# Two transformer-like blocks on one core: the forget gates' pipeline in the first block, and the last gate with the final norm's weight

## The chip, the cores and the metric

The kernel runs on one core of one Trainium2 chip. The core has TensorE (PE: matrix products; PEld: loading its weights), VectorE (DVE), ScalarE (ACT), GpSimd (POOL) and SyncE (SP, which here only issues DMA transfers). Each engine works through its own instructions in order; they meet through semaphores. The metric is the device time of one execution in microseconds; lower is better.

## The reference, cut to what matters

256 tokens of 1024 features go through two blocks. The first has a gated linear recurrence in two directions (HGRN), a spatial gating unit and a layer of 16 experts; the second has gated linear attention, a convolution and a last gate, and a final norm. The change touches the HGRN's forget gates and the end of the second block:

```python
def hgrn_forget(z, lb):
    f = lb + (1 - lb) * jax.nn.sigmoid(z.astype(jnp.float32))
    return jnp.log(f), 1 - f

def hgrn_final_state(k, logf, v):
    b = jnp.cumsum(logf.astype(jnp.float32), axis=1)
    w = k.astype(jnp.float32) * jnp.exp(b[:, -1:] - b)
    return jnp.einsum('bthk,bthv->bhkv', w, v.astype(jnp.float32))
...
        ple_gate = jax.nn.sigmoid(jnp.einsum('bsd,de->bse', rms_norm(x, norm_ple_g[i]), w_ple_gate[i]))
        x = x + ple_gate * jnp.einsum('bsq,qd->bsd', p[i], w_ple_proj[i])
    return rms_norm(x, norm_final_g)
```

The state of 256 context tokens (`hgrn_final_state`) is needed before the 256 tokens proper are scanned, so the gates are computed for 512 tokens at once: for two directions d and four heads h, eight gates in all.

## The kernel before, in words

Everything is kept with features on the 128 partitions and tokens along the row. All instructions are written out by hand, engine by engine, in five functions (`sync`, `scalar`, `vector`, `gpsimd`, `tensor`); the order in each function is the order of that engine's queue, and every `wait_ge` names the event that is waited for.

**Weights.** The dense weights come in tiles of 1 MB. A tile is used in two parts, for more precision from fast products: `hi(n)` on ScalarE (L503 to L508) makes the rounded part `whi`, `lo(n)` on VectorE (L942 to L945) the remainder `wslot_r`; TensorE takes three products for each block of 128 rows (`mm3`, L1660 to L1682). Tiles 0 and 1 are the two halves of q (`Q`), 2 and 3 the forward gates (`F`), 4 and 5 the backward gates (`B`), 6 and 7 the values (`V`). `hi` of tile n waits until tile n - 3 has been used, since there are three buffers for rounded parts.

**Sigmoids.** A product result is clamped from below on VectorE (`clamp`, L969, reads the accumulator bank and so frees it), then ScalarE takes Exp, Ln and Exp (`sigmoid`, L516 to L523).

**The q halves** (L554 and L973). VectorE clamps half hh, ScalarE takes its sigmoid, VectorE multiplies (L976), and then comes tile hh + 3: conversion on ScalarE, remainder on VectorE.

**The forget gates** (L558 to L572 and L979 to L1007). The eight gates pass through two sets of three buffers: f (`tmp[0]` or `tmp[3]`), lf (its logarithm) and cu. For a gate VectorE computes f from the sigmoid (L989), clamps the next gate (L993, once the gate two back has finished with the buffer), takes 1 - f for tokens and context (kx L996, kc L997), scans the logarithms of both (L1001, L1002), makes a weight remainder after every second gate (L1004), waits for ScalarE's decay (L570, an Exp of the context's scan) and multiplies it in (w, L1007, kept in `wctx`, which lies where the context's input was). ScalarE takes the logarithm (L564), then the next gate's sigmoid, then the decay, and after every second gate converts a weight tile (L572).

**Behind the gates** VectorE and GpSimd make the operands EK and EQ of the first score products (VectorE L1031 to L1046, GpSimd L1604 and L1605, ScalarE's Exp L588 and L590); TensorE meanwhile does the first five of eight value products (L1778, L1781) and a piece of the modulation weights (L1645), and then the scores (L1766). Eight more levels of scores follow, each with a piece of other products. Then come the mixer's output and the experts, whose weights (pairs of 2 MB) SyncE asks for as soon as a place in the slots is free.

**The end** (`take`, `gated`, `take_block`, `gated_block`, `squares_added`, L1531 to L1564; order at L1566 to L1582). The last gate's product comes in three pairs of feature blocks and two single blocks. For each, `take` multiplies by the norm factor and clamps, ScalarE takes the sigmoid, `gated` multiplies by the projection and adds to x (`XX`). ScalarE squares x (L862, L866), VectorE adds squares in pairs, TensorE sums them over the features (L2292 to L2301, with small filler products, `keep_on`, between), ScalarE makes rstd (L512, L514), and VectorE multiplies x by the final weight and rstd, block by block (L1582), while SyncE stores pairs of blocks (L491 to L493). The order of ScalarE's part stands at L868 to L879.

Of the kernel before, what the change touches and what calls it, by code (L numbers as in the profile page):

```python
# [64 lines left out]
def program(nc, a, out):  # L65
    ctx = ExitStack()
    with ctx:
# [93 lines left out]
        wctx = SA = XC  # L161
        MG, MGl = SB, v8(MGl0)
# [216 lines left out]
        def sync(e):  # L379
# [111 lines left out]
            for c in range(4):  # L491
                e.wait_ge(*v_x.at("final", 2 * c + 1))
                e.dma_start(out.rearrange("(k p) t -> p k t", p=128)[:, 2 * c:2 * c + 2, :], MG2[:, 2 * c:2 * c + 2, :]).then_inc(*stored())  # L493
# [3 lines left out]
        def scalar(e):  # L497
# [56 lines left out]
            for hh in range(2):  # L554
                sigmoid(tmp[hh], "q", hh)
                hi(NO["Q", hh] + 3)

            gate_of = [(d, h) for d in range(2) for h in range(4)]  # L558
            for i in range(9):
                if i:  # L560
                    d, h = gate_of[i - 1]
                    f, lf, cu = tmp[(h % 2) * 3:(h % 2) * 3 + 3]
                    e.wait_ge(*v_mid.at("f", d, h))
                    e.activation(lf, f, ACT.Ln).then_inc(*a_h("lf", d, h))  # L564
                if i < 8:
                    sigmoid(tmp[i % 2 * 3], "f", *gate_of[i])
# [300 lines left out]

            sigmoid(tp2[0], "ple", 0)  # L868
            sigmoid(tp2[1], "ple", 1)
            squares_of(0)  # L870
            sigmoid(tp2[0], "ple", 2)
            sigmoid(tp2[4][:, 0:256], "last", 0)
            squares_of(1)
            squares_of(2)
            sigmoid(tp2[5][:, 0:256], "last", 1)
            square_of(6)
# [5 lines left out]
        def vector(e):  # L882
# [90 lines left out]
            for hh in range(2):  # L973
                clamp(tmp[hh], B_of["q", hh], "q", hh)
                e.wait_ge(*a_sig.at("q", hh))
                e.tensor_tensor(pair(qT, hh), tmp[hh], B_of["q", hh], ALU.mult).then_inc(*v_left("q", hh))  # L976
                lo(NO["Q", hh] + 3)

            gate_of = [(d, h) for d in range(2) for h in range(4)]  # L979
            for i in range(9):  # L980
                if i:
                    d, h = gate_of[i - 1]
                    f, lf, cu = tmp[(h % 2) * 3:(h % 2) * 3 + 3]
                    kx, bx = (kf, kb)[d], (bf, bb)[d]
                    st = -1 if d else 1
                    e.wait_ge(*a_sig.at("f", d, h))
                    if i == 1:
                        e.wait_ge(*v_step.at("lbv"))
                    e.tensor_scalar(f, f, olb(d, h), lb(d, h), ALU.mult, ALU.add).then_inc(*v_mid("f", d, h))  # L989
                if i < 8:  # L990
                    if i >= 2:
                        e.wait_ge(*v_mid.at("w", *gate_of[i - 2]))
                    clamp(tmp[i % 2 * 3], B_of["f", gate_of[i][0], gate_of[i][1]], "f", *gate_of[i])  # L993
                if i:
                    e.wait_ge(*v_mid.at("f", d, h))
# [3 lines left out]
                    if i == 1:  # L999
                        e.wait_ge(*g_misc.at("ones"))  # L1000
# [1371 lines left out]
```

## Time and profile before

| | us |
|---|---|
| median of three runs | 1553.87 (1553.62 to 1556.77) |
| the profiled execution, its own time | 1555.35 |
| its span, first to last instruction | 1553.5 |
| TensorE / VectorE / ScalarE / GpSimd busy | 1193.7 / 561.6 / 422.0 / 30.0 |

The rows in the section on the trace come from the profiled execution. Times are counted from the start of the span. "L1582" is a line of the kernel. "a<-b,c" names what is written and read, and the shapes stand behind it; "x8" merges eight such instructions. The bracket at the end of a row gives the engine's idle time before it and what ended it. Neighbours on one engine can overlap by somewhat less than 0.1 us. PEclk is the granted clock of TensorE as a share of its full speed.

### The profile page before, as it was taken

The page shows a single profiled execution, that of the slowest core. Times are in us where ns is not written, and L with a number is a line of the kernel's source. Part 1 is how long each engine was busy: PE and PEld are TensorE (multiplying, and loading weights), DVE is VectorE, ACT ScalarE, POOL GpSimd, SP SyncE. Part 2 cuts the span into 40 slices and gives each one's busy share as a digit, 9 for nine tenths or more (in the row PEclk, how much of TensorE's full clock was granted, in tenths as well). Part 3 has the DMA queues.
Part 4 walks back from the last instruction along what each step waited for, and adds up shares of the span by engine and source line. Part 5 has one row for each costly group of instructions (what it writes and reads, how often), then busy time and mean ns, then how long its engine had stood idle before and what let it go on. Part 6 is the DMA issues. An engine that isn't in the chain of part 4 may idle for free.

```text
span 1553.5 us, 18579 instructions
## 1 busy us (share of the span) xinstructions
PE 1193.7 (77%) x8106; PEld 726.1 (47%) x8106; DVE 561.6 (36%) x828; ACT 422.0 (27%) x550; POOL 30.0 (2%) x36
## 2 busy tenths in 40 slices
PE   4999999999656666556666656656655899999997
PEld 1878899953111111112111111111211589999997
DVE  3787876521101101101101101101101497777566
ACT  3575656232000000000000000000000454467544
POOL 0002100000000000000000000000000000000000
PEclk9999999999888868888868878878878999999999
DMA  9645859699999999999999999999999855555551
GB/s 363 215 157 188 316 198 339 221 398 428 428 427 427 429 427 428 427 428 429 426 429 427 429 427 429 428 427 428 427 428 428 329 163 163 163 188 182 186 183 49
DMA packets 118720, 520.90 MB, mean 335 GB/s; under 512 B 7265, under 2 KB 85089, under 8 KB 90737
## 3 DMA queue, kind: packets, MB, share of 16 engines
q1 hardware_dynamic: 118496, 519.64, 83.6%
q8 instruction: 64, 1.05, 0.3%
q14 instruction: 16, 0.12, 0.0%
q10 hardware_dynamic: 144, 0.09, 0.0%
HBM read 518.66 MB, written 1.05 MB: 335 GB/s over the span
## 4 chain that ended last, share of the span: by engine, by line
DMA 54%; PE 37%; DVE 4%; ACT 3%; issue 1%; SPq 1%; DVEq 0%; ACTq 0%
DMA pair<-in_wu 27%; PE B L1667 15%; DMA pair<-in_wd 12%; DMA pair<-in_wg 11%; PE B L1675 5%; PE B L2067 4%; DMA wslot<-in_w_in 4%; PE B L1679 2%; PE B L1778 1%; PE B L2101 1%; PE B L1766 1%; DVE wslot_r L945 1%; PE B L1645 1%; DMA wslot<-in_w_out 1%; ACT whi L508 1%
## 5 line engine op out<-in xcount | busy, mean ns | idle before, releaser
L2067 PE MATMUL B<-pair,xs 128*32 128x512 f32 x2048 | 320.4, 751 | 206.4 <-DMA pair<-in_wu 124.9
L2067 PEld LDWEIGHTS B<-pair,xs 128*32 128x32 f32 x2048 | 62.9, 124 | 424.7 <-issue 183.1
L2101 PE MATMUL B<-pair,hidT 128*32 128x512 f32 x1008 | 159.3, 764 | 101.9 <-DMA pair<-in_wd 94.4
L1667 PE MATMUL B<-hnh,whj 128*128 128x256 f32 x488 | 138.1, 283 | 0.0
L1667 PE MATMUL B<-hnh,wslot_r 128*128 128x256 f32 x488 | 137.6, 282 | 0.0
L1667 PE MATMUL B<-hn_r,whj 128*128 128x256 f32 x488 | 137.1, 281 | 0.0
L945 DVE TENSOR_TENSOR wslot_r<-wslot,whj 128x2048 fp32r<-128x2048 f32 x52 | 118.8, 2288 | 31.1 <-ACT whj L508 31.0
L2101 PEld LDWEIGHTS B<-pair,hidT 128*32 128x32 f32 x1008 | 31.2, 124 | 211.0 <-DMA pair<-in_wd 140.4
L508 ACT ACTIVATE whj<-wslot 128x2048 fp32r<-128x2048 f32 x51 | 97.2, 1913 | 87.6 <-PE B L1667 82.0
L1267 DVE SCALAR_TENSOR_TENSOR x<-B,mod,x 128x256 f32<-128x256 f32 x128 | 55.9, 479 | 153.6 <-PE B L2046 153.6
L1287 DVE TENSOR_TENSOR hid<-sgm,B 128x512 f32<-128x512 f32 x16 | 11.0, 687 | 266.0 <-PE B L2067 266.0
L1298 DVE COPY ye<-B 128x512 f32<-128x512 f32 x15 | 10.4, 691 | 263.3 <-PE B L2101 263.3
L1667 PEld LDWEIGHTS B<-hnh,wslot_r 128*128 128x128 f32 x488 | 93.6, 192 | 0.0
L1667 PEld LDWEIGHTS B<-hn_r,whj 128*128 128x128 f32 x488 | 91.8, 188 | 0.1
L1667 PEld LDWEIGHTS B<-hnh,whj 128*128 128x128 f32 x488 | 91.6, 188 | 0.1
L735 ACT ACTIVATE hidT<-B 128x512 f32<-128x512 f32 x16 | 9.6, 597 | 276.7 <-PE B L2086 276.7
L729 ACT ACTIVATE gt<-B 128x256 f32<-128x256 f32 x16 | 6.1, 383 | 275.8 <-PE B L2078 275.8
L1675 PE MATMUL B<-hh,whi 128*128 128x256 f32 (+1 forms) x272 | 77.2, 313 | 0.0
L1675 PE MATMUL B<-h_r,whi 128*128 128x256 f32 (+1 forms) x272 | 75.8, 308 | 0.0
L744 ACT ACTIVATE ye<-B 128x512 f32<-128x512 f32 x15 | 9.0, 597 | 241.0 <-PE B L2101 241.0
L945 DVE TENSOR_TENSOR wslot_r<-wslot,whi 128x2048 fp32r<-128x2048 f32 x30 | 68.5, 2284 | 14.0 <-ACT whi L508 11.7
L508 ACT ACTIVATE whi<-wslot 128x2048 fp32r<-128x2048 f32 x30 | 57.2, 1905 | 33.8 <-PE B L1679 23.0
(487 smaller groups left out, 1891.6 us busy)
## 6 DMA issues: line engine op xcount, KB each, us to landing
pair<-in_wg SPq DMA_DIRECT2D x64, 2048.0 KB, 41.2
pair<-in_wu SPq DMA_DIRECT2D x64, 2048.0 KB, 41.0
pair<-in_wd SPq DMA_DIRECT2D x62, 2048.0 KB, 41.0
wslot<-in_w_in SPq DMA_DIRECT2D x58, 1024.0 KB, 5.2
aslot<-in_ada_w SPq DMA_DIRECT2D x20, 1024.0 KB, 7.4
wslot<-in_ada_w SPq DMA_DIRECT2D x4, 1024.0 KB, 9.3
wslot<-in_w_out SPq DMA_DIRECT2D x4, 1024.0 KB, 8.7
wslot<-in_wa SPq DMA_DIRECT2D x4, 1024.0 KB, 5.1
```

The lines of the kernel that those rows point to most:

```text
L508: e.activation(hi_(n), raw(n), ACT.Copy).then_inc(*a_hi(n))
L945: e.tensor_tensor(lo_(n), raw(n), hi_(n).bitcast(F32), ALU.subtract).then_inc(*v_lo(n))
L1267: e.scalar_tensor_tensor(XX[:, db, :], B[scat_bank(x, db // 2)][:, 256 * (db % 2):256 * (db % 2) + 256], mod[:, 40 + db, 0:1], XX[:, db, : ...
L1287: e.tensor_tensor(hid, sgm, B[1], ALU.mult).then_inc(*v_moe("hid", x))
L1645: mm = e.matmul(B[0][32 * j:32 * j + 32, :], csil[:, k, :], slots[s][:, 512 * j:512 * j + 512], start=k == 0, stop=k == 7)
L1667: mm = e.matmul(ps, w[:, k, :], x(k), start=k == 0 and j == 0, stop=k == kn - 1 and j == 2)
L1675: e.matmul(ps, l, r, start=k == 0 and j == 0, stop=False)
L1679: mm = e.matmul(ps, l, r, start=False, stop=k == kn - 1)
L1766: mm = e.matmul(B[4 + j][:, half(h)], K0[:, h, half(j)], Q0[:, h, half(i)], start=True, stop=True)
L1778: e.matmul(ps, x[:, 4 * half_k + k, tk], wh[:, k, :], start=half_k == 0 and k == 0 and x is ah, stop=False)
L2067: mm = e.matmul(B[b][32 * j:32 * j + 32, :], XS[x // 8][:, k, 32 * (x % 8):32 * (x % 8) + 32], tile_at_page(t)[:, 512 * j:512 * j + 512], ...
L2101: mm = e.matmul(B[3 + db][32 * r:32 * r + 32, :], hidT[:, 128 * c + 32 * j:128 * c + 32 * j + 32], v2(tile_at_page(t + c // 2))[:, c % 2, ...
```

## The change

Forget gates: f takes turns over three buffers (`gate_buf`; the third is the part of `wctx` that the last two gates will fill), and w of a gate is computed in the next gate's turn, behind that gate's clamp, kx and kc. The q halves: `hi` and `lo` of tiles 3 and 4 come ahead of the sigmoid and of its product. The last gate: pair 1 is taken ahead of gating pair 0, and the rest of the order follows. Final norm: x times the final weight is computed before rstd is there, five blocks on ScalarE and three on VectorE; behind rstd are four multiplications of two blocks each, and SyncE waits for those.

```diff
--- before.py
+++ after.py
@@ -159,6 +159,7 @@
         bsb = v4(put("bsb", 512))
         assert pos[0] <= TOT
         wctx = SA = XC
+        gate_buf = (tmp[0], tmp[3], wctx[:, 6:8, :].rearrange("p i t -> p (i t)"))
         MG, MGl = SB, v8(MGl0)
         for i, at in enumerate((XC_at, wtok_at, u_at, pt_at, HTh_at, HTh_at + SLOT)):
             slots.append(put(f"aslot{i}", SLOT, at))
@@ -489,7 +490,7 @@
                     e.dma_start(wgk[0:16, :], a["w_gk2"]).then_inc(*l_gk())
 
             for c in range(4):
-                e.wait_ge(*v_x.at("final", 2 * c + 1))
+                e.wait_ge(*v_x.at("final", c))
                 e.dma_start(out.rearrange("(k p) t -> p k t", p=128)[:, 2 * c:2 * c + 2, :], MG2[:, 2 * c:2 * c + 2, :]).then_inc(*stored())
             e.wait_ge(*stored.now())
 
@@ -552,18 +553,18 @@
                 rounded_h(1, k)
             hi(2)
             for hh in range(2):
+                hi(NO["Q", hh] + 3)
                 sigmoid(tmp[hh], "q", hh)
-                hi(NO["Q", hh] + 3)
 
             gate_of = [(d, h) for d in range(2) for h in range(4)]
             for i in range(9):
                 if i:
                     d, h = gate_of[i - 1]
-                    f, lf, cu = tmp[(h % 2) * 3:(h % 2) * 3 + 3]
+                    f, lf, cu = gate_buf[(i - 1) % 3], *tmp[3 * (h % 2) + 1:3 * (h % 2) + 3]
                     e.wait_ge(*v_mid.at("f", d, h))
                     e.activation(lf, f, ACT.Ln).then_inc(*a_h("lf", d, h))
                 if i < 8:
-                    sigmoid(tmp[i % 2 * 3], "f", *gate_of[i])
+                    sigmoid(gate_buf[i % 3], "f", *gate_of[i])
                 if i:
                     e.wait_ge(*v_mid.at("cum", d, h))
                     last = cu[:, 0:1] if d else cu[:, 255:256]
@@ -865,15 +866,22 @@
                 e.wait_ge(*v_x.at("last", k - 6))
                 e.activation(sqb[:, k, :], XX[:, k, :], ACT.Square).then_inc(*a_step("fin", k))
 
+            def weighted(*ks):
+                for k in ks:
+                    e.activation(MG2[:, k, :], XX[:, k, :], ACT.Copy, scale=vc_("nfin", k)).then_inc(*a_step("weighted", k))
+
             sigmoid(tp2[0], "ple", 0)
             sigmoid(tp2[1], "ple", 1)
             squares_of(0)
+            weighted(0, 1)
+            squares_of(1)
+            weighted(2, 3)
             sigmoid(tp2[0], "ple", 2)
             sigmoid(tp2[4][:, 0:256], "last", 0)
-            squares_of(1)
             squares_of(2)
+            square_of(6)
             sigmoid(tp2[5][:, 0:256], "last", 1)
-            square_of(6)
+            weighted(4)
             square_of(7)
             e.wait_ge(*p_sum.at("fin"))
             rstd(rt3, B[5][:, 0:256], D, "fin")
@@ -972,39 +980,53 @@
 
             for hh in range(2):
                 clamp(tmp[hh], B_of["q", hh], "q", hh)
+                lo(NO["Q", hh] + 3)
                 e.wait_ge(*a_sig.at("q", hh))
                 e.tensor_tensor(pair(qT, hh), tmp[hh], B_of["q", hh], ALU.mult).then_inc(*v_left("q", hh))
-                lo(NO["Q", hh] + 3)
 
             gate_of = [(d, h) for d in range(2) for h in range(4)]
-            for i in range(9):
-                if i:
-                    d, h = gate_of[i - 1]
-                    f, lf, cu = tmp[(h % 2) * 3:(h % 2) * 3 + 3]
-                    kx, bx = (kf, kb)[d], (bf, bb)[d]
-                    st = -1 if d else 1
-                    e.wait_ge(*a_sig.at("f", d, h))
-                    if i == 1:
-                        e.wait_ge(*v_step.at("lbv"))
-                    e.tensor_scalar(f, f, olb(d, h), lb(d, h), ALU.mult, ALU.add).then_inc(*v_mid("f", d, h))
-                if i < 8:
-                    if i >= 2:
-                        e.wait_ge(*v_mid.at("w", *gate_of[i - 2]))
-                    clamp(tmp[i % 2 * 3], B_of["f", gate_of[i][0], gate_of[i][1]], "f", *gate_of[i])
-                if i:
-                    e.wait_ge(*v_mid.at("f", d, h))
-                    e.tensor_scalar(kx[:, h, :], f[:, 256:512], -1.0, 1.0, ALU.mult, ALU.add).then_inc(*v_step())
-                    e.tensor_scalar(cu[:, 256:512], f[:, 0:256], -1.0, 1.0, ALU.mult, ALU.add).then_inc(*v_step("kc", d, h))
-                    e.wait_ge(*a_h.at("lf", d, h))
-                    if i == 1:
-                        e.wait_ge(*g_misc.at("ones"))
-                    e.tensor_tensor_scan(bx[:, h, ::st], onr, lf[:, 256:512][:, ::st], 0.0, ALU.mult, ALU.add).then_inc(*v_step("b", d, h))
-                    e.tensor_tensor_scan(cu[:, 0:256][:, ::st], onr, lf[:, 0:256][:, ::st], 0.0, ALU.mult, ALU.add).then_inc(*v_mid("cum", d, h))
-                    if i in (3, 5, 7):
-                        lo(NO["FB"[gate_of[i - 2][0]], gate_of[i - 2][1] // 2] + 3)
-                    e.wait_ge(*a_h.at("decay", d, h))
-                    e.wait_ge(*v_step.at("kc", d, h))
-                    e.tensor_tensor(wctx[:, 4 * d + h, :], cu[:, 256:512], f[:, 0:256], ALU.mult).then_inc(*v_mid("w", d, h))
+
+            def gate_clamp(u):
+
+                if u >= 3:
+                    e.wait_ge(*v_mid.at("w", *gate_of[u - 3]))
+                clamp(gate_buf[u % 3], B_of["f", gate_of[u][0], gate_of[u][1]], "f", *gate_of[u])
+
+            def gate_state(u):
+                d, h = gate_of[u]
+                f, cu = gate_buf[u % 3], tmp[3 * (h % 2) + 2]
+                e.wait_ge(*a_h.at("decay", d, h))
+                e.wait_ge(*v_step.at("kc", d, h))
+                if u == 6:
+                    e.wait_ge(*v_mid.at("w", 1, 1))
+                e.tensor_tensor(wctx[:, 4 * d + h, :], cu[:, 256:512], f[:, 0:256], ALU.mult).then_inc(*v_mid("w", d, h))
+
+            gate_clamp(0)
+            for u, (d, h) in enumerate(gate_of):
+                f, lf, cu = gate_buf[u % 3], *tmp[3 * (h % 2) + 1:3 * (h % 2) + 3]
+                kx, bx = (kf, kb)[d], (bf, bb)[d]
+                st = -1 if d else 1
+                e.wait_ge(*a_sig.at("f", d, h))
+                if u == 0:
+                    e.wait_ge(*v_step.at("lbv"))
+                e.tensor_scalar(f, f, olb(d, h), lb(d, h), ALU.mult, ALU.add).then_inc(*v_mid("f", d, h))
+                if u < 7:
+                    gate_clamp(u + 1)
+                e.wait_ge(*v_mid.at("f", d, h))
+                e.tensor_scalar(kx[:, h, :], f[:, 256:512], -1.0, 1.0, ALU.mult, ALU.add).then_inc(*v_step())
+                if u >= 2:
+                    e.wait_ge(*v_mid.at("w", *gate_of[u - 2]))
+                e.tensor_scalar(cu[:, 256:512], f[:, 0:256], -1.0, 1.0, ALU.mult, ALU.add).then_inc(*v_step("kc", d, h))
+                if u:
+                    gate_state(u - 1)
+                e.wait_ge(*a_h.at("lf", d, h))
+                if u == 0:
+                    e.wait_ge(*g_misc.at("ones"))
+                e.tensor_tensor_scan(bx[:, h, ::st], onr, lf[:, 256:512][:, ::st], 0.0, ALU.mult, ALU.add).then_inc(*v_step("b", d, h))
+                e.tensor_tensor_scan(cu[:, 0:256][:, ::st], onr, lf[:, 0:256][:, ::st], 0.0, ALU.mult, ALU.add).then_inc(*v_mid("cum", d, h))
+                if u in (2, 4, 6):
+                    lo(NO["FB"[gate_of[u - 1][0]], gate_of[u - 1][1] // 2] + 3)
+            gate_state(7)
 
             def elements(li, rest=None):
 
@@ -1565,21 +1587,29 @@
 
             e.wait_ge(*a_norm.at("ple"))
             take(0)
+            take(1)
             gated(0)
-            take(1)
             gated(1)
             squares_added(0)
             take(2)
+            squares_added(1)
             take_block(0)
             gated(2)
+            gated_block(0)
             take_block(1)
-            gated_block(0)
-            squares_added(1)
             squares_added(2)
             gated_block(1)
+            for k in (5, 6, 7):
+                if k == 7:
+                    e.wait_ge(*v_x.at("last", 1))
+                e.tensor_scalar(MG2[:, k, :], XX[:, k, :], vc_("nfin", k), None, ALU.mult).then_inc(*v_step("weighted", k))
             e.wait_ge(*a_norm.at("fin"))
-            for k in range(8):
-                e.scalar_tensor_tensor(MG2[:, k, :], XX[:, k, :], vc_("nfin", k), rt3, ALU.mult, ALU.mult).then_inc(*v_x("final", k))
+            e.wait_ge(*v_step.at("weighted", 7))
+            e.wait_ge(*a_step.at("weighted", 4))
+            rt_2 = rt3.rearrange("p (o t) -> p o t", o=1).broadcast_to([128, 2, 256])
+            for c in range(4):
+                o = MG2[:, 2 * c:2 * c + 2, :]
+                e.tensor_tensor(o, o, rt_2, ALU.mult).then_inc(*v_x("final", c))
 
 
         def gpsimd(e):
```

## Rows read from the trace of the kernel before

**Rows 1.** The chain of waits: start us, length us, what

```profile
117.60 2.23 PE B L1778 x8
120.77 1.84 PE B L1778 x8
...
134.17 1.79 PE B L1766 x16
...
260.45 12.88 DMA wslot<-in_w_out
```

**Rows 2.** The timeline of TensorE: start, length, line, operation, count, [idle before <- releaser]

```profile
63.21 0.39 PE L1675 MATMUL B<-hh,whi 128*128 128x512 f32 x1
...
96.33 0.39 PE L1778 MATMUL B<-whi,hh 128*128 128x512 f32 x1
...
111.33 1.09 PE L1781 MATMUL B<-wslot_r,hh 128*128 128x512 f32 x4
114.33 3.27 PE L1766 MATMUL B<-EQ,EK 128*128 128x128 f32 x16 [1.91 <-DVE EQ L1046]
```

**Rows 3.** Windows: length, busy PE, PEld, DVE, ACT, POOL, PEclk, DMA share, GB/s

```profile
115.00:116.00 1.00, 1.00 (x7) 1.00 (x6) 1.00 (x2) 0.49 (x1) 0.00 (x0) 0.50 1.02 426
...
1545.00:1546.00 1.00, 1.00 (x6) 0.76 (x4) 0.48 (x2) 0.42 (x1) 0.00 (x0) 1.00 0.00 0
```

**Rows 4.** The timeline of VectorE at the gates

```profile
69.13 0.68 DVE L971 TENSOR_SCALAR tmp<-B 128x512 f32<-128x512 f32 x1
...
98.99 0.42 DVE L1007 TENSOR_TENSOR ctx<-tmp,tmp 128x256 f32<-128x256 f32 x1 [0.94 <-ACT tmp L570]
...
99.79 0.68 DVE L971 TENSOR_SCALAR tmp<-B 128x512 f32<-128x512 f32 x1
...
101.31 0.69 DVE L1001 TENSOR_TENSOR_SCAN bb<-ones,tmp 128x256 f32<-128x256 f32 x1 [0.44 <-ACT tmp L564]
...
102.50 2.27 DVE L945 TENSOR_TENSOR wslot_r<-wslot,whi 128x2048 fp32r<-128x2048 f32 x1
...
108.58 1.53 DVE L1031 TENSOR_TENSOR EK<-bf 128x512 f32<-128x512 f32 x1
```

**Rows 5.** The timeline of ScalarE ahead of the gates

```profile
56.21 0.63 ACT L519 ACTIVATE tmp<-tmp 128x512 f32<-128x512 f32 x1 [7.84 <-DVE tmp L971]
...
58.17 1.90 ACT L508 ACTIVATE whi<-wslot 128x2048 fp32r<-128x2048 f32 x1
```

**Rows 6.** Windows of 20 us, columns as in rows 3

```profile
140.00:160.00 20.00, 20.00 (x165) 16.14 (x164) 19.68 (x28) 14.27 (x23) 4.89 (x4) 1.00 0.80 296
...
280.00:300.00 20.00, 19.63 (x168) 19.63 (x169) 11.39 (x17) 6.25 (x6) 0.00 (x0) 1.00 0.54 178
```

**Rows 7.** The timeline of TensorE at the end

```profile
1524.03 0.47 PE L1667 MATMUL B<-hnh,whj 128*128 128x256 f32 x1
...
1541.18 0.59 PE L2292 MATMUL B<-vk,ones 128*128 128x256 f32 x2
...
1544.26 1.13 PE L2296 MATMUL B<-vk,ones 128*128 128x256 f32 x4 [1.15 <-DVE vk L1564]
```

**Rows 8.** The timeline of VectorE at the end

```profile
1532.80 0.68 DVE L1537 TENSOR_TENSOR tp<-B,rs 128x512 f32<-128x512 f32 x1
...
1542.33 0.42 DVE L1551 TENSOR_TENSOR tp<-B,rs 128x256 f32<-128x256 f32 x1
...
1545.09 0.42 DVE L1560 TENSOR_TENSOR x<-x,tp 128x256 f32<-128x256 f32 x1
1547.71 3.26 DVE L1582 SCALAR_TENSOR_TENSOR PT<-x,vec,rt 128x256 f32<-128x256 f32 x8 [2.19 <-ACT rt L514]
```

**Rows 9.** The timeline of ScalarE at the end

```profile
1520.21 0.89 ACT L853 ACTIVATE hnh<-x,vec 128x256 fp32r<-128x256 f32 x2
```

**Rows 10.** Windows of half a us, columns as in rows 3

```profile
1549.50:1550.00 0.50, 0.00 (x0) 0.00 (x0) 0.50 (x2) 0.00 (x0) 0.00 (x0) 0.50 0.90 317
```

**Rows 11.** The timeline of SyncE at the end

```profile
1548.62 2.75 SPq L493 DMA_DIRECT2D out_dram<-PT  x4
```

## The prediction

> **What bounds the kernel now.** I read the chain of waits first, because a change counts only where that chain passes. In the first 114 us it runs through VectorE and ScalarE, in the end on the eight forget gates; from 117 us on it is TensorE for a long way [rows 1]. So I looked next at where TensorE itself stands still around the gates. It doesn't during them: product units of 5.52 us follow each other from 63.21 to 96.33 (six units in 33.12 us), and the values' products follow to 112.42. Only then is there a pause of 1.91 us, ended by VectorE's EQ, the last operand of the first score products [rows 2]. The pause has a second price. The granted clock drops to 0.50, the lower of the two levels (1.2 instead of 2.4 GHz) [rows 3]: the 16 score products take 3.27 us where the next level's take 1.79, and eight value products take 2.23 where a later eight take 1.84 [rows 1, 2]. In all the gates hold TensorE up by 1.91 + 1.48 + 0.39 = 3.78 us, and nothing that they do before 112.42 costs anything.
>
> Then the timelines of VectorE and ScalarE, for why EQ is late. VectorE clamps the first gate at 69.13 and the eighth at 99.79, 4.38 us a gate, faster than TensorE's 5.52: it is late because it started late. From the eighth clamp to the first score operand (EK, 108.58) 8.79 us pass [rows 4].
>
> **The start of the gates.** Before, each half of q is clamp, sigmoid, product, and only then the weight conversion on ScalarE and its remainder on VectorE, one after the other. After, ScalarE converts tile 3 ahead of the sigmoid. It has been idle for 7.84 us by 56.21, so the 1.90 us of a conversion lie in that gap [rows 5] (cover left: 5.9 us). The remainder, 2.27 us [rows 4], runs on VectorE beside the sigmoid of 56.21 to about 58.2, and the product ends at about 59.0. The second half repeats this: clamp to 59.6, conversion of tile 4 from 58.17 to 60.1, remainder from 60.1 to 62.4 beside the sigmoid, product to 63.0. The first gate is clamped at about 62.9, 6.2 us sooner. The transfers of these tiles are issued as before; were tile 4 late, ScalarE would stand at its conversion with the second sigmoid queued behind it.
>
> **The gates themselves.** With three buffers the last product of a gate (w) moves behind the next gate's clamp, so that VectorE no longer waits for ScalarE's decay at the end of each gate (0.94 us on four of them) [rows 4]. This buys little by itself: starting at 62.9, even the old pace reaches the eighth clamp at 62.9 + 7 × 4.38 = 93.6, and TensorE doesn't finish that unit before 96.33. So from about the fourth gate on VectorE waits for TensorE at each clamp, and the eighth falls at about 96.6. A clamp that waits now holds up what is queued behind it on VectorE (kx and kc, w of the gate before, two scans, a remainder), and on ScalarE the next sigmoid, with the decay behind it. At the eighth clamp all of that lies on the path. The added waits on w look two and three gates back in VectorE's own order and cost nothing; w of the sixth gate comes in ahead of the seventh's scans, and w of the seventh goes out from in front of the last gate, which cancels. Behind the eighth clamp I therefore count the old 8.79 us, less the 0.44 us in which the seventh gate's scan waited for its logarithm [rows 4]: 8.35. EK starts at 104.95, 3.6 us sooner, and EQ is ready at about 110.7, against TensorE's 112.42. With the uncut 8.79 it would be 111.1. Either way the pause closes, with 1.3 to 1.7 us to spare. GpSimd's half of EQ starts on the last b scan and moves along with it.
>
> Term one: **-3.78 us**. Its bounds are 0 (another wait at the same place) and -3.78 (this pause can't give more).
>
> On the clock, the rows show a fall to 0.50 after the pause of 1.91 us, and at the end of the kernel none after one of 1.15 us, the clock being 1.00 right behind it [rows 3, 7]. The Trainium skill, "TensorE: Matmul & The Clock Gate", section "Part 1: The HAM clock gate", says that the point at which the clock changes varies between runs of the same kernel. By that the second price need not be paid in every timed run, and in a run of before that doesn't pay it the first term is -1.91; one profiled execution can't show it.
>
> **Does it reach the end?** In the levels that follow TensorE is busy 20.00 of 20 us and VectorE 19.68 [rows 6], so both must come forward together; they do, by 3.8 and 3.6 us. After that I ask whether a transfer holds the time. A tile of the mixer's output weights takes 12.88 us to land, behind expert pairs [rows 1]; but SyncE asks for both on events of TensorE, so the collision moves as a whole. The DMA engines are 0.54 busy at 280 to 300 us [rows 6], so the long expert stream starts when it is asked for and not when an earlier one ends. I cost this at nothing.
>
> **The end of the kernel.** TensorE finishes gate pairs 1 and 2 and the two last blocks at about 1529.8, 1535.5, 1538.3 and 1541.2 (144 products in 17.15 us from 1524.03) [rows 7]. VectorE takes pair 1 only at 1532.80, behind the gating of pair 0, and block 1 only at 1542.33 [rows 8]. After, pair 1 is taken at 1529.9, while pair 0's sigmoid runs, and its clamp ends at 1531.0, just before that sigmoid does (about 1531.4). Pair 2 is then taken when TensorE has it, at 1535.6, clamped by 1536.7, its sigmoid (2.0 us) done by 1538.8. Block 0's sigmoid ends at 1540.5, its gating at 1541.4; block 1 is taken at that moment, 0.95 us sooner than before, TensorE having just finished it. Its gating ends at about 1544.45 instead of 1545.51 [rows 8], and the closing square, sum and rstd keep their length. That is 1.05 us, and at most 1.15, since block 1 isn't there before 1541.2.
>
> The final weight: five products move to ScalarE, nearest row 0.45 us each (two in 0.89, the same shape with a column scale) [rows 9], four of them before pair 2's sigmoid. They end at about 1536.35 against a clamp at 1536.7: this cover is thin, 0.35 us, and what exceeds it is paid in full. Three go to VectorE, at most 0.42 each like the 256-wide addition there, while the sum and rstd run (2.19 us idle) [rows 8]: nothing. Behind rstd stand four products 512 wide instead of eight 256 wide. The nearest 512-wide one, with its operand broadcast in the same way, takes 0.68, so all take at most 2.7 us instead of 3.26, and the first pair leaves 0.2 sooner (SyncE issued at 0.91 behind the start) [rows 8, 11]. What is it worth? If VectorE set the end, 0.6. But the four stores keep the DMA engines at 0.90 from the first on [rows 10], and 1.05 MB at 317 GB/s is 3.3 us, longer than either. I take 0.25, near the lower end of 0.2.
>
> Term two: -1.05 - 0.25 = **-1.3 us**, bounds -0.2 (ScalarE's copies eat the first part) and -1.75.
>
> **Sum.** -3.78 - 1.3 = -5.1 us. The profiled execution took 1555.35 us for a span of 1553.5, which would become 1548.4; it stood 1.5 above the median of 1553.87. I apply the difference to the median: **1548.8 us**, own range 1547.5 to 1550.3.
>
> **The rivals.** 0.2% is 3.1 us, about what a measurement of this kernel can tell.
> - *The pause goes, but the clock's part is not regained* (a fall elsewhere, or none in the timed runs of before): -1.91 - 1.3 gives 1550.7, on the line between faster and same. For it: two pauses in one trace that ended differently [rows 3, 7]. Chance 0.14.
> - *The gates don't start earlier in effect*: tile 3 or 4 is late, or VectorE, held at TensorE's clamps, brings EQ no sooner. Only term two is left: 1552.6. Against it: 1.3 us or more of room at EQ. Chance 0.12.
> - *More than forecast*: VectorE's extra room removes small waits in the levels, and the stores follow VectorE: about 1546.5. Chance 0.08.
> - *Slower*: a TensorE that no longer pauses at 112 us is granted the lower clock somewhere in the levels, up to 300 us. A us there at 0.50 does half its work, so it costs 0.5. From 10.2 us at the low level the gain is gone, from 16.4 the kernel is slower by 0.2%; 20 us would give 1548.8 + 10 = 1558.8. Against it: 1.00 through 140 to 160 us under full load [rows 6]. Chance 0.04.
> - The forecast keeps 0.62.
>
> Faster by over 0.2%: nearly all of the forecast (0.60), half the first rival (0.07), the third (0.08): 0.75. Same: 0.02 + 0.07 + 0.11 = 0.20. Slower: 0.05. The range 1546.8 to 1551.3 takes in the forecast, the first rival and part of the third; it leaves out the second and the last, 0.16, and 0.04 of the third.
>
> **What would show it.** Right: no TensorE pause at 112 us and clock 1.00 from 114 to 119; the first gate clamped near 63, EK near 105; the first score products in 1.8 us; 3.8 us still there when the experts begin; rstd ending near 1542.8, 3.8 of that from the front. Wrong: a pause before the first scores that EQ still ends; a front that is early at 130 us and no longer so at 370; ScalarE's copies in front of pair 2's sigmoid.

## The result and the profile after

| | before, us | after, us | ratio |
|---|---|---|---|
| timed, first comparison (19 and 19 runs) | 1554.18 (1553.02 to 1556.77) | 1551.77 (1550.58 to 1552.83) | 0.9982 [0.9975, 0.9989] |
| timed again later (32 and 10 runs) | 1555.02 (1553.02 to 1557.64) | 1551.40 (1550.58 to 1553.68) | 0.9977 [0.9968, 0.9986] |
| the profiled execution, its own time | 1555.35 | 1551.04 | |

The change is faster, by 2.4 us between the medians of the first comparison and 3.6 in the second, about 3 in all. Forecast were 5.1. The pair of profiled executions differs by 4.3.

The chain of waits of the changed kernel (start, length, what):

```profile
40.91 4.10 PE B L1741 x20
45.01 1.89 PE B L1745 x16
...
94.91 1.87 PE B L1709 x8
...
109.73 2.04 PE B L1808 x8
112.71 1.78 PE B L1796 x16
114.49 1.85 PE B L1808 x8
...
256.97 12.82 DMA wslot<-in_w_out
```

The lines left out are TensorE as well, from 40.91 to 256.95, but for 0.7 us of ScalarE at 125.3. Before, VectorE and ScalarE set the time up to the scores; now TensorE does. The scores take 1.78, and the value products on either side follow without a gap [rows 1]. The wait for the mixer's output weights is unchanged (12.82 against 12.88) and starts 3.5 sooner.

TensorE's timeline around the scores, then the window that showed 0.50 before [rows 2, 3]:

```profile
111.61 1.09 PE L1811 MATMUL B<-wslot_r,hh 128*128 128x512 f32 x4
112.55 1.95 PE L1796 MATMUL B<-EQ,EK 128*128 128x128 f32 x16
```

```profile
115.00:116.00 1.00, 1.00 (x6) 0.79 (x5) 1.00 (x2) 1.00 (x2) 1.00 (x1) 1.00 1.02 426
```

No bracket stands behind the scores: the pause is gone, and the clock is 1.00. VectorE's timeline says why [rows 4]:

```profile
55.42 0.68 DVE L979 TENSOR_SCALAR tmp<-B 128x512 f32<-128x512 f32 x1
...
62.83 0.69 DVE L979 TENSOR_SCALAR tmp<-B 128x512 f32<-128x512 f32 x1
...
96.89 0.69 DVE L979 TENSOR_SCALAR tmp<-B 128x512 f32<-128x512 f32 x1 [2.16 <-PE B L1709]
...
105.23 1.53 DVE L1053 TENSOR_TENSOR EK<-bf 128x512 f32<-128x512 f32 x1
...
109.70 1.22 DVE L1068 TENSOR_TENSOR EQ<-qT,EQ 128x1024 f32<-128x1024 f32 x1
```

The first gate is clamped at 62.83 and the eighth at 96.89, where VectorE has waited 2.16 us for TensorE. EQ is done at 110.92, 1.6 us ahead of the scores.

The end, on VectorE, ScalarE and SyncE [rows 8, 9, 11]:

```profile
1524.97 0.68 DVE L1559 TENSOR_TENSOR tp<-B,rs 128x512 f32<-128x512 f32 x1
...
1526.84 0.69 DVE L1559 TENSOR_TENSOR tp<-B,rs 128x512 f32<-128x512 f32 x1 [0.73 <-PE B L1697]
...
1535.32 0.42 DVE L1573 TENSOR_TENSOR tp<-B,rs 128x256 f32<-128x256 f32 x1 [1.34 <-PE B L1697]
...
1538.35 0.42 DVE L1573 TENSOR_TENSOR tp<-B,rs 128x256 f32<-128x256 f32 x1
...
1540.57 0.43 DVE L1580 TENSOR_TENSOR tp<-tp,pp 128x256 f32<-128x256 f32 x1 [1.14 <-ACT tp L524]
1541.03 0.43 DVE L1582 TENSOR_TENSOR x<-x,tp 128x256 f32<-128x256 f32 x1
1541.38 0.87 DVE L1605 TENSOR_SCALAR PT<-x,vec 128x256 f32<-128x256 f32 x3
1543.65 2.50 DVE L1612 TENSOR_TENSOR PT<-PT,rt 128x512 f32<-128x512 f32 x4 [1.40 <-ACT rt L515]
```

```profile
1530.57 0.89 ACT L871 ACTIVATE PT<-x,vec 128x256 f32<-128x256 f32 x2
...
1532.16 0.89 ACT L871 ACTIVATE PT<-x,vec 128x256 f32<-128x256 f32 x2
1533.68 0.63 ACT L520 ACTIVATE tp<-tp 128x512 f32<-128x512 f32 x1 [0.62 <-DVE tp L1561]
```

```profile
1544.37 2.18 SPq L494 DMA_DIRECT2D out_dram<-PT  x4
```

From the take of pair 0 (1528.20 before) to the last addition to x, 16.06 us pass instead of 16.89. From that addition to the first store 3.34 instead of 3.53. From the first store to the end, 4.83 instead of 4.88: there the stores set the pace. In sum 1.07 us.

So in this pair of profiles the pause is closed and the clock stays at 1.00, and in the timed runs some 2 us of the 5.1 are missing all the same. The experiments look for them.

### The profile page after: what moved, and what is told of

Read it like the earlier page. It is cut to its first block, busy times and chain, and to the rows that moved or that the text cites. A ratio compares the mean times of both kernels' runs of the same rounds, so it can differ in the third digit from the quotient of the medians.

```text
span 1549.2 us, 18583 instructions
## 1 busy us (share of the span) xinstructions
PE 1193.7 (77%) x8106; PEld 725.8 (47%) x8106; DVE 561.7 (36%) x827; ACT 424.9 (27%) x555; POOL 30.0 (2%) x36
## 3 DMA queue, kind: packets, MB, share of 16 engines
q8 instruction: 64, 1.05, 0.3%
HBM read 518.66 MB, written 1.05 MB: 335 GB/s over the span
## 4 chain that ended last, share of the span: by engine, by line
DMA 55%; PE 41%; DVE 1%; ACT 1%; SPq 1%; issue 1%; DVEq 0%
DMA pair<-in_wu 27%; PE B L1697 16%; DMA pair<-in_wd 12%; DMA pair<-in_wg 11%; PE B L1705 7%; DMA wslot<-in_w_in 4%; PE B L2097 4%; PE B L1709 3%; PE B L1808 2%; PE B L2131 1%; PE B L1796 1%; PE B L1675 1%; PE B L1811 1%; DMA wslot<-in_w_out 1%; PE B L2058 0%
## 5 line engine op out<-in xcount | busy, mean ns | idle before, releaser
L2076 PE MATMUL B<-gt,ye 128*128 128x256 f32 x256 | 65.4, 400 | 1.6
```

The source lines that it names most:

```text
L2076: mm = e.matmul(B[b][:, 256 * j:256 * j + 256], YE[:, half(db)], Gt, start=True, stop=True)
```

## The experiments

Where runs are compared stage by stage, three events of a profile serve: VectorE's clamp of the first q half (55.49 in the first profile of before), SyncE's first request for expert weights, and TensorE's sum for the last gate's norm (1523.78 there). The three rows of before, then the last two of the changed kernel (its q clamp, 55.42, stands above):

```profile
55.49 0.68 DVE L971 TENSOR_SCALAR tmp<-B 128x512 f32<-128x512 f32 x1
216.19 0.82 SPq L429 DMA_DIRECT2D pair<-in_wg  x2
1523.78 0.59 PE L2279 MATMUL B<-sq,ones 128*128 128x256 f32 x2
```

```profile
212.71 0.82 SPq L430 DMA_DIRECT2D pair<-in_wg  x2
1520.55 0.59 PE L2309 MATMUL B<-sq,ones 128*128 128x256 f32 x2
```

The expectations weigh three theories of what is missing: A, the clock's price is paid only in some executions of before (from pause_filled on this is A2, and A1 that it is always paid); B, the front's gain is given back later; C, the end's gain isn't there.

### One half of the change at a time

front_only has the gates and the q order of the change and the old end; tail_only the new end alone. q_order_only and gates_only divide the front:

```diff
 q_order_only: the sigmoids and products of q only
+                hi(NO["Q", hh] + 3)
                 sigmoid(tmp[hh], "q", hh)
-                hi(NO["Q", hh] + 3)
...
+                lo(NO["Q", hh] + 3)
                 e.wait_ge(*a_sig.at("q", hh))
                 e.tensor_tensor(pair(qT, hh), tmp[hh], B_of["q", hh], ALU.mult).then_inc(*v_left("q", hh))
-                lo(NO["Q", hh] + 3)
 gates_only: gate_buf, gate_clamp and gate_state of the change, q in the old order
```

front_only:

> The forget gates and the order around q as changed, the end as before. Theory A (the lower clock after TensorE's pause is paid only in some executions of the kernel before): the pause of 1.91 us is gone in every run, its clock price of 1.87 in some, so 1.9 to 3.8 us faster than before, about 2.8. Theory B (the front's gain is kept up to the experts and given back in the expert stream or the second block): about 1.1 us faster, since the whole change measured 2.4 and the end should give 1.3. Theory C (the end's gain isn't there in the timed runs): 2.4 us faster, all of it. In the profile all three expect no pause of TensorE at 112 us and the first expert pair asked for near 212.5.

tail_only:

> The end as changed, the forget gates and q as before. Theories A and B: 1.3 us faster than before (1.05 from taking pair 1 early, 0.25 from the final multiplication). Theory C: no difference. In the profile the pause at 112 us is there again; theory A expects that the granted clock behind it is not always 0.50, so this profile is a second look at it.

q_order_only:

> Only the weight conversion and its remainder ahead of the q sigmoids; gates and end as before. By the prediction's replay this alone starts the gates 6.2 us sooner, the old gates catch up with TensorE, EK begins near 105 and the pause is gone: the same time as the front alone, within 0.3 us. The rival (it takes the third buffer to keep the gates at TensorE's pace) expects EK near 108 and a pause of 1 us or more.

gates_only:

> Only the three buffers and the later product of each gate; q and the end as before. The first clamp stays at 69.1 and each gate gets about 0.9 us shorter where it waited for the decay, until TensorE is the pace: the eighth clamp near 97.6, EK near 106.7, EQ near 112.4, so the pause is all but closed (0 to 0.3 us), and the time is within 0.5 us of the front alone. The rival (the gates' depth is worth nothing without the early start) expects EK near 108.6 and the old pause of 1.9 us.

Measured, against before at 1554.33 (33 runs): front_only 1553.1, ratio 0.9990 [0.9981, 0.9998]; tail_only 1553.37, 0.9991 [0.9982, 1.0000]; q_order_only 1552.89, 0.9990 [0.9981, 0.9998]; gates_only 1552.39, 0.9989 [0.9980, 0.9997]. Each half gives about 1 to 1.5 us, so the front's term is the one that is short. The intervals don't divide the theories; tail_only's reaches 1.0000. The profiles do for C: the first store comes 23.82 us behind the norm sum in tail_only and in the four profiles of the changed kernel, and 24.83 to 24.85 in the nine profiles with the old end, so the end's gain is there and C falls. B is taken up below.

In their profiles q_order_only (EK 105.81) and gates_only (EK 107.06, first clamp 69.27) each close the pause alone, and the two parts of the front don't add. In q_order_only EQ is done at 111.50, 1.7 us ahead of the scores. In gates_only it is done at 112.75, 57.12 us behind the q clamp, and there is no pause because TensorE came at 57.59; a TensorE that came at 56.85, as in front_only, would still have waited.

tail_only held the first surprise. Its front is that of before, and its pause 1.67 us, but behind it the clock stayed at 1.00 and the 16 scores took 2.05 us instead of 3.27. The clock's price is not paid each time.

### Filling the pause; the kernel before again

pause_filled keeps before's wait and gives TensorE something to do in it (theory A1: the price is always paid; A2: in some executions):

```diff
                 if s == 0:
                     Q0 = qT
+                if li == 0:
+                    bank(1)
+                    for _ in range(7):
+                        e.matmul(B[1][:, 0:128], ident, ident, start=True, stop=True)
                 e.wait_ge(*v_kq.at(li))
```

> The kernel before with seven products of the identity matrix ahead of TensorE's wait for the last gated query, in a bank that nothing reads there: the scores still start when VectorE's EQ is done (about 114), but TensorE is busy in what was the pause. Theory A1 (the clock falls behind the pause in every execution, and this price of 1.87 us belongs to the change's gain in full): 1.9 us faster than before, 1552.4, ratio 0.9988. Theory A2 (the clock falls behind the pause only in some executions: it did in the profile of before, and did not in that of tail_only, with a pause of 1.67): 0 to 0.9 us faster, 1553.4 to 1554.3, ratio 0.9994 to 1.000. By both the trace shows the clock at 1.00 from 112 to 120 and the 16 scores in 1.8 to 2.1 us.

Measured: 1554.52 against 1554.87, ratio 0.9996 [0.9987, 1.0005]. A1's 0.9988 stands at the edge of the interval, A2's values inside. Its timeline of TensorE:

```profile
112.21 1.72 PE L1764 MATMUL B<-ident 128*128 128x128 f32 x14
114.18 2.05 PE L1770 MATMUL B<-EQ,EK 128*128 128x128 f32 x16 [0.25 <-DVE EQ L1046]
```

The first scores take 2.05 here with the clock at 1.00, not the 1.79 that the forecast took from the next level.

Three more profiles of before, unchanged, before_again_1 to 3:

> The kernel before unchanged, for a second profile of it. Theory A1: pause of 1.9 at 112, the clock at 0.5 to 0.7 from 114 to 118 and the 16 scores in 3.2 to 3.3 us, as in the first profile. Theory A2: scores at 113.9 to 114.4 each time, but the pause is 0.9 to 2.0 by where the early clock let TensorE arrive, and the clock behind it either falls (scores 3.2 to 3.3) or stays at 1.00 (scores 1.8 to 2.1), even chances.

> The kernel before unchanged, a further profile. Theory A1: the clock falls behind the pause at 112 and the 16 scores take 3.2 us. Theory A2: it falls in some executions only; of four profiles with the pause so far it fell in two (pauses of 1.90 and 1.91) and stayed in two (1.67 and 1.75), so that here either is as likely. By A2 the first expert weights are asked for 160.7 us after VectorE's first query clamp where it falls and 159.1 where it does not.

> As before_again_2: A1 the fall and 160.7 us from the first query clamp to the first expert weights; A2 either, 160.7 with the fall and 159.1 without.

TensorE in before_again_1, and a window of it:

```profile
113.90 2.05 PE L1766 MATMUL B<-EQ,EK 128*128 128x128 f32 x16 [1.75 <-DVE EQ L1046]
```

```profile
115.00:116.00 1.00, 1.00 (x10) 0.98 (x9) 1.00 (x2) 0.92 (x1) 0.00 (x0) 1.00 1.02 426
```

and the same in before_again_2:

```profile
114.05 3.15 PE L1766 MATMUL B<-EQ,EK 128*128 128x128 f32 x16 [1.87 <-DVE EQ L1046]
```

```profile
115.00:116.00 1.00, 1.00 (x7) 1.00 (x6) 1.00 (x2) 0.77 (x1) 0.00 (x0) 0.50 1.02 426
```

One kernel, two outcomes. In before_again_3 (pause 1.23) the clock stayed too. A1 falls.

### The changed kernel again, and TensorE's early clock

> The changed kernel unchanged, a further profile. Both theories: no pause at 112 and the clock at 1.00 there. Theory A2: the scores start 57.0 to 57.8 us after the first query clamp (58.84 in the kernel before), the first expert weights are asked for 157.2 to 157.8 us after it, so that the front gives 1.3 to 1.9 us against a profile of before without the fall. Theory A1: 157.2 to 157.4 every time.

> As after_again_1: A2 157.2 to 157.8 us from the first query clamp to the first expert weights, by how late TensorE comes to the scores; A1 157.2 to 157.4.

after_same_chip, timed beside the last kernels:

> The changed kernel beside the others on the same chip. Theory A2, from the profiles so far (1.0 to 1.8 at the front, 1.57 more where before's clock fell, which it did in three of six profiles, and 1.05 at the end): 2.0 to 4.4 us faster, about 3.2 in the mean, ratio 0.9979 with an interval of some 0.0009 to each side. Theory A1: 4.6 to 5.1 faster, ratio 0.9968 to 0.997.

It took 1551.40 against 1555.02, ratio 0.9977 [0.9968, 0.9986], as A2 expected. None of the four profiles of the changed kernel has a pause; TensorE comes to the scores 57.13, 57.21, 57.58 and 57.90 us behind the first q clamp. Where the spread comes from is seen at 34 to 46 us, where TensorE has waited 4 us for the first hidden states and runs at 0.50 for a time. The wait, in the changed kernel:

```profile
36.57 0.55 PE L1741 MATMUL B<-hh,whi 128*128 128x256 f32 x1 [4.03 <-DVE h_r L965]
```

Two kernels put products there. after_early_busy and before_early_busy have fourteen behind `ada_rows(0)`:

```diff
             ada_rows(0)
+            bank(6)
+            for _ in range(14):
+                e.matmul(B[6][:, 0:128], ident, ident, start=True, stop=True)
```

> The changed kernel with fourteen products of the identity matrix (some 3.0 us) where TensorE waits about 4 us for the first rounded hidden state, at 32.6 to 36.6. Theory A2 (behind this early wait the clock falls at 36 to 44 in some executions, as the windows of five kernels show at 0.50 to 0.70, and TensorE, which paces the front once the gates are early, then reaches the scores at 112.9 to 113.2 where it could at 112.2): clock 1.00 from 36 to 44, scores at 112.0 to 112.3, and 0.3 to 0.8 us faster than the changed kernel, 1551.0 to 1551.5, ratio to before 0.9976 to 0.998. Theory A1 (the early clock doesn't matter): scores at 112.2 to 113.2 and 1551.8, ratio 0.9984. If the products run at the lower clock themselves, they last 6 us and the first query product starts 2 us later: then slower than the changed kernel.

> The kernel before with the same fourteen products at 32.6. Theory A2 (in the kernel before VectorE's chain of gates sets the scores' start, so that what TensorE loses or gains early only lengthens or shortens its pause at 112): no gain, 1554.0 to 1554.5, ratio 0.9997 to 1.0002; scores at 113.9 to 114.4 after a pause of 1.7 to 2.1. Theory A1 (TensorE's early clock is worth the same in both kernels): 0.3 to 0.8 us faster than before, as in the changed kernel.

after_early_busy: 1552.04 against 1554.87, 0.9982 [0.9973, 0.9991], no gain over the change. A miss: the products themselves ran at 0.63 of the clock from 32 to 36 us, the first query product started at 36.89 instead of 36.57, and from 42 to 44 us the clock was at 0.50 again. Its ratio is near that of the rival A1 (0.9984), so this run leaves open whether the early clock matters. before_early_busy: 1.0000 [0.9991, 1.0009], as A2 expected, though its products slipped in the same way (the first query product at 38.35), so it shows only that an early loss is absorbed: the pause was 1.90 and the scores came at the usual place.

after_early_filled also fills the short waits ahead of that one:

```diff
             for k in range(8):
                 ada(0, k)
+                if k >= 5:
+                    if k == 5:
+                        e.wait_ge(*l_id.at())
+                    fill((5, 5, 3)[k - 5])
...
             ada_rows(0)
+            fill(15)
...
             for k in range(8):
+                if k == 3:
+                    fill(5)
                 e.wait_ge(*v_h.at("lo", 0, k))
```

> The changed kernel with products of the identity matrix in all of TensorE's early waits: five behind each of the sixth and seventh groups of conditioning products, three behind the eighth, fifteen at 32.6 and five at the wait of 1.3 to 1.8 us near 39.6. Theory A2: the clock stays at 1.00 from 28 to 48, the scores start 56.8 to 57.1 us after the first query clamp (57.1 to 57.9 in the changed kernel's four profiles), the first expert weights are asked for 156.9 to 157.2 us after it, and the time is 0 to 0.8 us below the changed kernel's. Rival: the clock there falls all the same, or VectorE's gates set the scores' start by then, and nothing is gained.

A window of the changed kernel (columns as in rows 3), and the same of after_early_filled:

```profile
42.00:44.00 2.00, 2.00 (x11) 2.00 (x11) 1.93 (x6) 2.00 (x4) 0.00 (x0) 0.50 1.11 356
```

```profile
42.00:44.00 2.00, 1.91 (x12) 1.47 (x12) 1.90 (x6) 2.00 (x4) 0.00 (x0) 1.00 1.11 357
```

The clock is 1.00 from 24 to 52 us, the scores start 56.84 behind the q clamp, and the expert weights are asked for 157.01 behind it: as expected, and the same as in front_only (56.85 and 157.01), whose clock was at 0.50 from 32 to 36 us and at 1.00 from 40 to 52. So the early stretch cost nothing where the clock was back by 40 us. Over the nine profiles with a new front the scores' start follows the granted clock from 44 to 46 us: at 1.00 (these two) 56.84 and 56.85, at 0.98 and 0.95 57.21 and 57.13, at 0.60 to 0.69 57.52 to 57.90, at 0.51 57.92. That fits the early clock as what sets the scores' start; after_early_filled alone changes it on purpose, with one profile. In time it is 1551.10 against the changed kernel's 1551.40 and 1555.02 of before, 0.9974 [0.9965, 0.9983]; the 0.3 us to the changed kernel are within what the runs resolve, so it isn't shown to be the better version.

### All profiles of the front together

All in us; the q clamp is VectorE's clamp of the first q half.

| profile | pause | 16 scores | from the q clamp to the scores | to the first expert weights |
|---|---|---|---|---|
| before | 1.91 | 3.27 | 58.84 | 160.70 |
| before_early_busy | 1.90 | 3.22 | 58.83 | 160.67 |
| before_again_2 | 1.87 | 3.15 | 58.85 | 160.71 |
| before_again_1 | 1.75 | 2.05 | 58.86 | 159.14 |
| tail_only | 1.67 | 2.05 | 58.85 | 159.10 |
| takes_only (below) | 1.32 | 2.05 | 58.84 | 159.22 |
| before_again_3 | 1.23 | 2.05 | 58.84 | 159.10 |
| final_only (below) | 1.19 | 2.05 | 58.84 | 159.11 |
| pause_filled | filled | 2.05 | 58.84 | 159.10 |
| q_order_only | none | 1.95 | 57.92 | 158.09 |
| gates_only | none | 1.95 | 57.59 | 157.77 |
| front_only | none | 1.95 | 56.85 | 157.01 |
| after, four profiles | none | 1.95 | 57.13 to 57.90 | 157.29, 157.38, 157.75, 158.07 |
| after_early_busy | none | 1.95 | 57.52 | 157.69 |
| after_early_filled | none | 1.95 | 56.84 | 157.01 |

Three things are to be read here. With the old front, VectorE's gates set the scores' start to within 0.03 us (58.83 to 58.86), however early TensorE is there; so the pause is long where TensorE came early. The fall costs 160.69 - 159.13 = 1.56 us, and it came in three of the eight profiles with an unfilled pause (two of four of the unchanged kernel); eight profiles fix this share only roughly. And with the whole new front the value moves with TensorE, by 1.06 us between the best and the worst (157.01 and 158.07). Against an execution of before without the fall the front is thus worth 1.0 to 2.1 us (four profiles of after: 1.5 in the mean), against one with it 2.6 to 3.7.

Is it given back later (theory B)? From the first expert weights to the last gate's norm sum, the nine profiles with the old front take 1308.27 us in the mean and the nine with a new one (q_order_only and gates_only among them) 1308.29. B, by which 2.7 of the front's 3.78 us would be lost again, falls. Single profiles lie between 1307.15 and 1310.04, so one pair can't show it: front_only took longest of all there.

### The two halves of the end

takes_only has the new order of `take` and `gated` (and of ScalarE's squares and sigmoids) with the old final multiplication; final_only the early final weight and the wide products with the old order:

```diff
 takes_only (VectorE)
             take(0)
-            gated(0)
             take(1)
+            gated(0)
...
 final_only (ScalarE)
             squares_of(0)
+            weighted(0, 1)
             sigmoid(tp2[0], "ple", 2)
             sigmoid(tp2[4][:, 0:256], "last", 0)
             squares_of(1)
             squares_of(2)
+            weighted(2, 3)
             sigmoid(tp2[5][:, 0:256], "last", 1)
             square_of(6)
+            weighted(4)
```

> The kernel before with the new order of taking and gating at the end alone, the final multiplication as before (eight on VectorE behind rstd). By the prediction's term two: the first store 1.05 us sooner after the pair's normalization sum than in before (24.84), 23.79; time 1.0 us below before. Rival (the take gives less, the final multiplication the rest, as tail_only's rows read: the last gating ended 0.83 sooner there): 24.0, time 0.8 below.

> The kernel before with the final weight multiplied in early (five on ScalarE, three on VectorE) and four wide products behind rstd, the takes in the old order. By the prediction: 0.25 us: the first store 0.2 sooner, 24.64, and 0.05 in the stores. Rival 1: the stores set the end whole, the first store 24.64 and 4.88 behind it, 0.2 us. Rival 2: ScalarE's copies hold up sigmoids in the old order, the first store at 24.8 to 25.5, no gain or a loss up to 0.7.

takes_only: the first store 24.02 us behind the norm sum (24.84 before, 23.82 with the whole end); 1553.44 against 1555.02, 0.9993 [0.9984, 1.0002]. In the profile the takes give 0.82, as its rival had it; the timed interval includes no gain. final_only: the first store 25.44 behind the sum, and 1555.43, 1.0006 [0.9997, 1.0015]: not faster, in the profile 0.6 later, rival 2. ScalarE, then VectorE, show where:

```profile
1543.07 0.89 ACT L870 ACTIVATE PT<-x,vec 128x256 f32<-128x256 f32 x2
1543.87 0.40 ACT L519 ACTIVATE tp<-tp 128x256 f32<-128x256 f32 x1
```

```profile
1545.29 0.42 DVE L1565 TENSOR_TENSOR tp<-tp,pp 128x256 f32<-128x256 f32 x1 [0.88 <-ACT tp L523]
```

Two copies stand in front of the last sigmoid, and VectorE waits 0.88 for it. In the change all four early copies lie ahead of pair 2's sigmoid, which only the new order of takes leaves room for. So the final weight is worth 0.20 behind the takes, and a loss where final_only put the copies; other places in the old order were not run.

## Why the prediction was off: one term, counted in full from one execution

**What held: the path and the closing of the pause.** First gate at 62.83 (62.9 forecast), eighth clamp at 96.89 on TensorE's pace (96.6), 8.34 us from there to EK (8.35), EQ done at 110.92 (110.7), pause closed, clock 1.00 behind it. The mixer's weights moved along (3.5 us sooner), and nothing was given back in the experts (1308.27 against 1308.29).

**Term one was mis-sized**: 3.78 forecast. The step that failed is the clock's second price. It was worked out as 1.48 + 0.39 = 1.87, from one profile and against another level's scores of 1.79, and taken off every execution. It measured 1.56, because the first level's scores take 2.05 there without a fall; and it is paid in three of eight profiles, 0.6 in the mean, an estimate from so few. Against an execution that pays it, with TensorE arriving early, the term nearly comes out: front_only against before is 160.70 - 157.01 = 3.69 us. The Trainium skill, "TensorE: Matmul & The Clock Gate", section "Part 1: The HAM clock gate", was quoted for just this, that the point of change varies between runs of the same kernel. It tells this of the rise at a kernel's start, and the four profiles of before show as much behind the pause (0.50 in two, 1.00 in two). The forecast named it and gave it 0.14.

The pause itself was counted at 1.91, as if TensorE always arrived 56.93 behind the q clamp, as in that profile. It arrives 57.1 to 57.9 in the changed kernel's profiles, by its early clock, and then the front returns 1.1 to 1.8 instead. Together: 1.5 + 0.6 = 2.1 us in place of 3.78.

**The execution and the median.** The difference was subtracted from the median, though the profile's own time stood 1.5 us above it. That excess looks like this very fall (1.56): the four profiled executions of the unchanged kernel took 1555.35 and 1555.93 with the fall, 1553.27 and 1553.97 without. But the median was one of three runs; against the later medians, 1554.18 to 1555.02, the excess is 0.3 to 1.2, so it is an argument and not shown. Where the median pays the price only in part, it can't be taken off in full. The excess was noted and not used.

**Term two**: 1.3 forecast, 1.07 measured. The final weight came out as counted (0.19 ahead of the stores, 0.05 in them, 0.25 forecast). The takes gave 0.83 instead of 1.05: block 1 is taken 13.38 us behind pair 0's take instead of 14.13, 0.75 sooner where 0.95 were forecast, since block 0 waits 1.34 for TensorE and its sigmoid ends 0.15 us after pair 2's gating. The thin cover over ScalarE's copies held, with 0.62 us to spare.

2.1 + 1.07 gives 3.2 us, between the two timed differences of 2.4 and 3.6. Of the rivals, the first (the clock's part is not regained: 1.91 + 1.3, so 3.2) came nearest, but its 3.2 is met in part by luck: some of the clock's part is regained, and not all of the pause.

**Open**: why the clock fell in those three profiles. The pauses were the longest there, and in all three the early clock was back at 1.00 from 40 to 42 us, where the other five stood at 0.50. The two go together in all eight, since TensorE then comes early and pauses long, and nothing was run that varies the one without the other.

## What to carry to other kernels

A price that a profile shows once (a clock fall above all) is to be weighted by how often it comes. Here three more profiles of the unchanged kernel showed that it isn't paid each time. Where there is only one profile, and its execution stands above the median by about that price, the forecast without the price deserves a large chance. A pause on an engine is worth only what the engine's own arrival allows; look upstream for what moves that arrival, because once the wait is gone the kernel inherits its spread. And parts of a change that serve the same wait don't add: in its profile either half of the front closed the pause, and the final weight, as placed here, paid only behind the new takes.

## What the runs showed of the hardware

At the same place of the program the granted clock was 0.50 in some executions and 1.00 in others (two each of the unchanged kernel's four profiles): behind pauses of 1.91, 1.90 and 1.87 the clock fell, behind 1.75, 1.67, 1.32, 1.23 and 1.19 it didn't. Between 28 and 48 us the clock was at 0.50 for a varying time in every profile but that of after_early_filled, in which TensorE had products in all of its early waits and the clock stayed at 1.00 from 24 to 52 us. In the kernel before, an early stretch at the low clock that lasted beyond 40 us was free, and even went with the cheaper executions: TensorE came later, paused less and kept its clock. Without the pause the same stretch costs up to 1.1 us.
